# Two expert tables copied into one with 8 KB rows, and one gather per expert in place of two

## The edit

An internal table in DRAM with rows of 8 KB receives U in the left half and V in the right half of each row. SyncE issues 128 copies of 256 rows (1 MB each) on the queue of the weight loads: one after each load from load 16 on, two after each load from MEM (55) to MEM + 22, until all 128 are issued, which is at load 120. GpSimd gathers one 8 KB row per token and item, 256 gathers in all, and waits for all copies before the first. The slots are 14 of 8 KB per partition, 6 open at first and 8 opening with later items. V products follow four items behind, and Gelu and the weights are computed for four items at a time.

```diff
+    both_tables = nc.dram_tensor("both_tables", (16384, 2 * D), F32, kind="Internal").ap()
+    COPIES, COPY_FROM = 128, 16
+    ROWS_PER_COPY = 2 * 16384 // COPIES
...
-    spots = [GS[:, i, :] for i in range(12)]
-    AFTER_OUT = len(spots)
-    spots += [a2(D), LB[:, :, :].rearrange("p a b -> p (a b)"), ar(5120, D)]
-    OVER_W3 = (len(spots) - 1,)
+    spots = [GS[:, 2 * i:2 * i + 2, :].rearrange("p a b -> p (a b)") for i in range(6)]
...
-    spots += [v[:, D * r:D * r + D] for v in QW[:4] for r in range(2)]
+    spots += QW
...
-    LAG = 8
+    LAG = 4
+    BATCHES = 16 // LAG
...
-    OPEN = {s: (0, ("out1", 3 if s in (4, 5, 6, 7) else 4 if s < AFTER_OUT else 2 if s in OVER_W3 else 1))
-            for s in range(EARLY)}
-    for i, j in enumerate((12, 13, 16, 20)):
-        OPEN.update({EARLY + 2 * i + r: (j, ("pq_mm", i + 3)) for r in range(2)})
+    OPEN = {s: (0, ("out1", 3 if s in (2, 3) else 4)) for s in range(EARLY)}
+    OPEN.update({EARLY + i: (j, ("pq_mm", i + 3)) for i, j in enumerate((6, 8, 12, 16, 22, 33, 44, 55))})
...
-                ins = mm(bank[4 + 2 * half + nb], diag[nd % 8], spots[s][:, nb * 512:nb * 512 + 512], lead,
+                ins = mm(bank[4 + 2 * half + nb], diag[nd % 8], spots[s][:, D + nb * 512:D + nb * 512 + 512], lead,
...
-                ins = nc.vector.tensor_tensor_reduce(spots[s], spots[s], xn_ps[n // 8], 1.0, 0.0, ALU.mult, ALU.add,
+                ins = nc.vector.tensor_tensor_reduce(spots[s][:, 0:D], spots[s][:, 0:D], xn_ps[n // 8], 1.0, 0.0, ALU.mult, ALU.add,
...
-                for name, table, row in (("U", A["peer_u_2"][0], j), ("V", A["peer_v_2"][0], j - LAG)):
...
+                    pool.wait_ge(S["both_tables"], 16 * COPIES)
+                    nc.gpsimd.indirect_dma_start(spots[s], None, both_tables, bass.IndirectOffsetOnAxis(
+                        un[m % 3]["idx"][:, j % 16:j % 16 + 1], 0)).then_inc(S["gather%d" % s], 16)
...
+        def copy(i):
+
+            a, rows = i // 2 * ROWS_PER_COPY, ROWS_PER_COPY
+            src = A["peer_v_2" if i % 2 else "peer_u_2"][0]
+            nc.sync.dma_start(both_tables[a:a + rows, D * (i % 2):D * (i % 2) + D], src[a:a + rows, :]).then_inc(S["both_tables"], 16)
...
+        copied = 0
         for n in range(4, len(plan)):
             load(n)
+            for _ in range(2 if MEM <= n < MEM + 23 else 1 if n >= COPY_FROM else 0):
+                if copied < COPIES:
+                    copy(copied)
+                    copied += 1
```

More of the change, by code:

```diff
@@ L378, in body @@
     fills, left, ring = [0] * len(spots), {s: OPEN[s][1] for s in OPEN}, collections.deque()
[L379 to L394, removed]
+    for row in range(256):
+        ring.extendleft(sorted((s for s in OPEN if OPEN[s][0] == row), key=lambda s: (OPEN[s][1][1], s), reverse=True))
+        s = ring[0]
+        ring.rotate(-1)
+        fills[s] += 16
+        slot[row], slot_free[row] = (s, fills[s]), left[s]
+        pe_no[row] = row
+        left[s] = ("v_mm", (row + 2) // 2)
+        if row % 16 == 15:
+            unit_done[row // 16] = (row + 1) // 2
     FINISH = {150: 0, 154: 1, 171: 2, 170: 3}
@@ L1248, in item @@
                 return
-            s, v = slot["V", j - LAG]
+            s, v = slot[j - LAG]
             half, nd = (j - LAG) // 128, pe_no[j - LAG]
@@ L1777, in item @@
                 nd = pe_no[j - LAG]
-                act.wait_ge(S["w"], 2 * m + mk // LAG + 1)
+                act.wait_ge(S["w"], BATCHES * m + mk // LAG + 1)
                 act.wait_ge(pe.own, pe.nth("v_mm", nd // 2 - 3))
@@ L2574, in item @@
             if j < 256:
-                s, v = slot["U", j]
+                s, v = slot[j]
                 dve.wait_ge(S["gather%d" % s], v)
                 dve.wait_ge(act.own, act.nth("xn_out", n // 8 + 1))
-                ins = nc.vector.tensor_tensor_reduce(spots[s], spots[s], xn_ps[n // 8], 1.0, 0.0, ALU.mult, ALU.add,
+                ins = nc.vector.tensor_tensor_reduce(spots[s][:, 0:D], spots[s][:, 0:D], xn_ps[n // 8], 1.0, 0.0, ALU.mult, ALU.add,
                                                      x["a"][:, kk:kk + 1])
@@ L2583, in item @@
                 m, mk = (j - LAG) // 16, (j - LAG) % 16
-                s, v = slot["V", j - LAG]
+                s, v = slot[j - LAG]
                 dve.wait_ge(S["gather%d" % s], v)
-                dve.wait_ge(S["w"], 2 * m + mk // LAG + 1)
+                dve.wait_ge(S["w"], BATCHES * m + mk // LAG + 1)
                 dve.wait_ge(S["v_add"], j - LAG - SHARED[0])
@@ L2589, in item @@
                     dve.wait_ge(dve.own, dve.nth("left_sum", 1))
-                nc.vector.scalar_tensor_tensor(out=H[:, 1, 0:512], in0=spots[s][:, 0:512], scalar=un[m % 3]["w"][:, mk:mk + 1],
+                nc.vector.scalar_tensor_tensor(out=H[:, 1, 0:512], in0=spots[s][:, D:D + 512], scalar=un[m % 3]["w"][:, mk:mk + 1],
                                                in1=H[:, 1, 0:512], op0=ALU.mult, op1=ALU.add).then_inc(S["v_add"], 1)
@@ L2603, in item @@
                 v = slice(LAG * g, LAG * g + LAG)
-                dve.wait_ge(act.own, act.nth("gelu", 2 * n + g + 1))
+                dve.wait_ge(act.own, act.nth("gelu", BATCHES * n + g + 1))
                 nc.vector.scalar_tensor_tensor(out=x["w"][:, v], in0=x["e"][:, v], scalar=x["r"], in1=x["g"][:, v],
@@ L2729, in pool_program @@
             for j in n:
-                for name, table, row in (("U", A["peer_u_2"][0], j), ("V", A["peer_v_2"][0], j - LAG)):
[L2731 to L2735, removed]
+                if j < 256:
+                    m = j // 16
+                    s, _ = slot[j]
+                    who, k = slot_free[j]
                     if who in pe.named:
@@ L2739, in pool_program @@
                         pool.wait_ge(S[who], k)
-                    pool.wait_ge(dve.own, dve.nth("idx", m + 2 if row > 7 else 1))
-                    nc.gpsimd.indirect_dma_start(spots[s], None, table, bass.IndirectOffsetOnAxis(
-                        un[m % 3]["idx"][:, row % 16:row % 16 + 1], 0)).then_inc(S["gather%d" % s], 16)
+                    pool.wait_ge(dve.own, dve.nth("idx", m + 2 if j > 7 else 1))
+                    pool.wait_ge(S["both_tables"], 16 * COPIES)
+                    nc.gpsimd.indirect_dma_start(spots[s], None, both_tables, bass.IndirectOffsetOnAxis(
+                        un[m % 3]["idx"][:, j % 16:j % 16 + 1], 0)).then_inc(S["gather%d" % s], 16)
                 if j == LAG - 1:
```

## The program it belongs to

```python
def peer_layer(h, w_q, keys, u, v):
    ...
    best, pos = lax.top_k(cand, PEER_TOPK)
    idx = jnp.take_along_axis(cidx, pos, axis=-1)
    gates = jax.nn.softmax(best, axis=-1)
    ...
    def expert_block(args):
        ht, it, gt = args
        ue = jnp.take(u, it, axis=0)
        act = jax.nn.gelu(jnp.einsum('tkd,td->tk', ue, ht), approximate=False)
        ve = jnp.take(v, it, axis=0)
        return jnp.einsum('tk,tkd->td', gt * act, ve)
```

## Baseline

| | before |
|---|---|
| profiled execution | 1645.92 us |
| span | 1644.7 us |
| granted TensorE clock, mean | 0.996 |
| PE / DVE / ACT / POOL busy | 90% / 66% / 40% / 33% |
| moved by DMA | 431.87 MB, mean 263 GB/s |
| an item's dot, VectorE | 1217 ns |
| a gather's descriptors, GpSimd | 951 to 952 ns |
| gather, from issue to landing | 12.1 to 13.9 us |
| 1 MB weight load, from issue to landing | 4.8 to 6.1 us, most of them |

### One profiled run, no edit

How to read it: one execution, slowest core, us unless ns; L and a number is a source line. 1 busy time by engine, 2 the same in 40 slices (tenths; PEclk the granted TensorE clock), 3 DMA queues, 4 the chain that set the end, 5 groups by cost and what they waited for, 6 DMA issues and landing times.

```text
span 1644.7 us, 19143 instructions
## 1 busy us (share of the span) xinstructions
PE 1485.0 (90%) x7179; PEld 1057.6 (64%) x7179; DVE 1086.1 (66%) x1972; ACT 656.3 (40%) x1100; POOL 542.7 (33%) x608
## 2 busy tenths in 40 slices
PE   7999999999999999999999999999777777777776
PEld 6888898888889788888899977563222222222222
DVE  5766655578575576666664769666666677766655
ACT  5545443787444455545473523222122222222211
POOL 1000000311000000000010037777777777777772
PEclk9999999999999999999999999999999999999999
DMA  8555545333344455556433489999999999999996
GB/s 281 189 185 184 193 155 186 103 104 128 128 132 163 135 173 192 192 179 198 148 129 129 168 305 396 411 411 412 411 411 412 410 412 411 411 411 411 411 412 271
DMA packets 199942, 431.87 MB, mean 263 GB/s; under 512 B 20773, under 2 KB 114090, under 8 KB 199850
## 3 DMA queue, kind: packets, MB, share of 16 engines
q0 software_dynamic: 73728, 268.47, 40.8%
q1 hardware_dynamic: 123312, 159.66, 29.4%
q10 hardware_dynamic: 2810, 2.52, 0.5%
HBM read 429.55 MB, written 1.05 MB: 262 GB/s over the span
## 4 chain that ended last, share of the span: by engine, by line
PE 53%; POOL 16%; DVE 10%; DMA 8%; issue 7%; ACT 5%; DVEq 1%; ACTq 0%; POOLq 0%
PE ps L431 52%; POOL GS L2741 9%; POOL RAW L2741 6%; DVE WL L1827 3%; DMA RAW<-in_peer_v_dram,AR 3%; ACT WH L1297 2%; DMA GS<-in_peer_v_dram,AR 2%; POOL AR L2741 1%; DMA RAW<-in_peer_u_dram,AR 1%; DMA GS<-in_peer_u_dram,AR 1%; POOL LB L2741 1%; DMA LB<-in_peer_u_dram,AR 1%; DVE XN L1864 1%; DVE H L1869 1%; DVE XX L1883 0%
## 5 line engine op out<-in xcount | busy, mean ns | idle before, releaser
L431 PE MATMUL ps<-XX,WH 128*128 128x256 f32 (+1 forms) x1872 | 466.4, 329 | 8.8 <-DVE XX L1883 5.1
L1827 DVE TENSOR_TENSOR WL<-RAW,WH 128x2048 fp32r<-128x2048 f32 x135 | 309.8, 2295 | 183.7 <-ACT WH L1297 182.7
L431 PE MATMUL ps<-XX,WL 128*128 128x256 f32 x1288 | 363.9, 283 | 0.0
L431 PEld LDWEIGHTS ps<-XX,WH 128*128 128x128 f32 x1872 | 315.8, 191 | 45.5 <-issue 5.3
L431 PE MATMUL ps<-GS,AR 128*128 128x512 f32 x526 | 256.0, 613 | 61.6 <-DMA GS<-in_peer_v_dram,AR 59.0
L1297 ACT ACTIVATE WH<-RAW 128x2048 fp32r<-128x2048 f32 x129 | 247.0, 1915 | 94.0 <-PE ps L431 93.7
L431 PEld LDWEIGHTS ps<-XX,WL 128*128 128x128 f32 x1288 | 246.3, 191 | 0.7
L2631 POOL TENSOR_TENSOR small<-small 128x1 f32<-128x1 f32 x28 | 15.4, 556 | 680.5 <-DVE small L1859 365.8
L431 PEld LDWEIGHTS ps<-GS,AR 128*128 128x128 f32 x526 | 92.1, 190 | 219.0 <-issue 130.2
L2578 DVE CUSTOM_DVE_ANT_0 GS<-GS,ps 128x1024 f32<-128x1024 f32 x135 | 163.9, 1217 | 83.6 <-DMA GS<-in_peer_u_dram,AR 82.1
L431 PE MATMUL ps<-RAW,AR 128*128 128x512 f32 x348 | 170.6, 615 | 42.1 <-DMA RAW<-in_peer_v_dram,AR 42.0
(11 more groups left out here) (376 smaller groups left out, 1920.3 us busy)
## 6 DMA issues: line engine op xcount, KB each, us to landing
RAW<-in_ffn_w_gu_dram SPq DMA_DIRECT2D x44, 1024.0 KB, 5.0
RAW<-in_w_in_dram SPq DMA_DIRECT2D x39, 1024.0 KB, 5.1
RAW<-in_ffn_w_down_dram SPq DMA_DIRECT2D x22, 1024.0 KB, 4.9
RAW<-in_w_out_dram SPq DMA_DIRECT2D x12, 1024.0 KB, 4.8
RAW<-in_xa_wkv_dram SPq DMA_DIRECT2D x8, 1024.0 KB, 5.8
RAW<-in_xa_wq_dram SPq DMA_DIRECT2D x4, 1024.0 KB, 6.1
RAW<-in_xa_wo_dram SPq DMA_DIRECT2D x4, 1024.0 KB, 4.8
RAW<-in_w_peer_q_dram SPq DMA_DIRECT2D x4, 1024.0 KB, 5.8
```

What stands on the lines that cost most here:

```text
L431: return nc.tensor.matmul(out_, lhsT, rhs, start=start, stop=stop, skip_group_check=True)
L1827: nc.vector.tensor_tensor(conv(1, k, kt), v, conv(0, k, kt).bitcast(F32), ALU.subtract).then_inc(S["lo"], 1)
```

## Expected

TensorE was taken to bound the kernel before the gathers, transfers from 1000 to 1600 us. 1647 + 230 (copies) - 20 (larger rows) + 5 (end) = 1862, about 1860 us, range 1620 to 1950.

## Measured

The kernel now needs 2.2% more time.

The kernel now takes 1682.58 us (median of 8 runs, 1679.79 to 1687.92) against 1646.78 us before (8 runs): a ratio of 1.0223, interval 1.021 to 1.0236, 36 us slower. The forecast was 1860 us.

The account below looks back on a forecast made before the run.

Parts of the forecast that it names:

- The copies' price: Weight-load queue: each copied byte read and written within 411 GB/s, 5.1 us per copy, 653 us for all; likeliest loss 230 us.
- The mechanism: Dense part before the gathers: loads queue behind copies, so TensorE starves, as the buffers hide little; likeliest loss 230 us.
- The idle time: From about 75 to 760 us, during loads 16 to 120: transfers idle 349 us, copies needing about 300 us more.
- The larger rows: Gather stage, 1000 to 1600 us: about 36,900 fewer packets at 17 ns, at most 39 us gained, 20 counted.
- The end: Behind the last gather: four dots and their products cost back some 5 us.
- The strongest way to the other side: Copies at 411 GB/s take 326 us, fit 349 us idle; larger rows gain 20 to 30: 1625 us; faster 0.27.
- the forecast's fit over two queues: Two large queues: cost per byte and per packet fitted to 63 ns (1.3 KB) and 146 ns (3.6 KB), about 17 ns per packet.

## Review

### Why the direction was right and the size wrong

**The main cause.** The change costs 36 us (1646.8 to 1682.6), and 31 to 32 of them are the copies where two follow each weight load. Put alone into the old kernel, the 128 copies took it from 1647.0 to 1678.9 us. With all 128 kept but never more than one behind a load, the full change took 1652.0 us, 0.8 us more than with the copies left out (1651.2 us). In the profile TensorE loses nothing from 75 to 330 us, where one copy follows each load (251.88 us busy, as before). It loses 33 us between about 330 and 600 us, in the mixer's output and cross attention, whose loads land 17 to 22 us after issue (medians from 420 to 560 us) in place of about 5. There the transfers are full, at 0.98 to 1.02 of the time. In the 140 us from 420 to 560 us 31 copies and 16 weight loads were issued; at the 2.9 us and 3.2 us that the next point derives these alone need about 141 us. Before the change the same 16 loads were issued within 111 us, from 410 to 521 us, as fast as TensorE consumed them; with two copies behind each they take 134 us, from 423 to 557 us, and with one copy behind each 109 us.

Of the 33.3 us, 22.7 are TensorE waiting and 10.6 are the same matmuls running longer: from 330 us to the end of cross attention's post-norm it was busy 240.6 us in place of 230.0, at a mean granted clock of 0.95 in place of 0.99. The clock was lowest, 0.74, from 540 to 560 us, behind 20 us in which TensorE was busy only 13.4 us.

**The copies' price: the step that failed.** The prediction had a copied byte cross one limit of 411 GB/s twice, hence 5.1 us for a copy of 1 MB, some 300 us more than the idle time, and a likeliest loss of 230 us. Measured, a copy takes 3.2 us of the queue's time at most (888 less 484 us, over 128; 3.0 us with one copy behind each load), and about 2.9 us where copies and loads alternate. That figure is an estimate from the stretch of 75 to 330 us: with the copies the transfers were busy 0.44x255 = 112 us longer and moved 161 GB/s more, 41 MB or 39 copies. A load alone took 3.2 us (484 us for 159.66 MB). Reading and writing do not share the 411 GB/s. From 600 to 760 us of the kernel with one copy behind each load the weight queue moved 55.38 MB, and 27 copies of 1.05 MB were issued; counting those twice, the memory carried 83.7 MB in 160 us, or 523 GB/s. The mechanism, loads queued behind copies and TensorE starved, was right, but it set in only in one stretch of some 270 us, not over the whole 740 us of copying (issued from 84 to 826 us).

The Trainium skill, page "DMA: Bandwidth & Descriptors", section "Latency and other measured facts", gives 214 GB/s per direction as the full rate of copies between HBM tensors, measured with another layout. This case does not bear it out: the 134.2 MB copied in 404 us of the queue are 332 GB/s read and as much written. The measurement decides.

**The idle time.** The prediction set 349 us of idle transfer time from 75 to 760 us against all copies. With the measured 3.0 us a copy the same sum gives 128x3.0 - 349 = 35 us (an estimate), near the 33 us lost: the price was the term that was wrong. What the sum does not say is where the loss arises and what avoids it. A load and two copies need 3.2 + 2x2.9 = 9.0 us of the transfers, where TensorE took a load every 7.4 us (16 within 111 us); with one copy they need 6.1 us. The 200 us ahead of the gathers, busy 0.47 before, took only the last ten copies (0.70 busy). With one copy per load until load 143 they took more (0.93 busy), and TensorE kept 195.5 us of work there.

**The larger rows: right in size, but they bought nothing.** The gain was put at 20 us out of an upper estimate of 39. The gathers went from 411 to 421 GB/s, so their 268.5 MB need 15.6 us less. With the copies left out, and 8 KB rows of U gathered in place of the experts' own rows, the kernel nevertheless takes 1651.2 us, 4.2 us more than before; its steady rate is the same 421 GB/s. Its profile adds up: the first gather is issued 0.9 us later (967.46 to 968.39), the time from there to the last gather's arrival falls by 4.1 us instead of 15.6, and the end grows by 7.5 us. The 11.5 us that are missing lie at the start: from 960 to 1080 us the transfers moved 353 in place of 389 GB/s, 4.3 MB less, which is 10 us at 421 GB/s, with some 9 us in which nothing moved. A slot (the buffer in which a gather lands) now holds U and V until TensorE's product with V, and six slots are open at first instead of 15 smaller ones. Between 960 and 1090 us GpSimd waited 72.6 us for TensorE: by the order in which the kernel hands out its slots 46 us for products with V that free a slot, 15 us for query tiles that open further slots, and 12 us before the first slots open. The kernel before waited 0.3 us for TensorE there, and 12 us for VectorE. That the slots cause the slow start is read from these waits; no run changed the slots alone. The forecast had no term for the start.

**The end.** Four dots and their products behind the last gather were put at 5 us. They took 7.5 us in the kernel without the copies (14.3 us from the last dot's start to the end, against 6.9 us from the start of the last accumulation that waited for V), and 6.9 us in the change as timed.

**The sum again.** In the profiled executions the first gather is 34.8 us late, the gathers take 4.5 us less, and the end 6.9 us more: 37.2 us, the difference of the spans 1681.9 and 1644.7. The strongest way to the other side, copies that fit and a gain of 20 to 30 us, was half right: the copies do fit when spread evenly, and still nothing is gained.

**Left open.** Whether a load in the doubled stretch suffers more from its place behind copies in one queue or from the lack of transfer time was not tried apart. What is shown is that with half the copies there both go away. Nor is it shown how much of the 11 us of slower matmuls would have been lost at full clock: TensorE makes only 8 of the 140 us of the chain that ended last from 420 to 560 us; copy issues and the landing of loads make most of it.

### What to carry to other kernels

Compare, stretch by stretch, the transfer time of a load and the copies behind it with the pace at which the loads are consumed, and use a measured price for a copy. In the doubled stretch the transfers were idle 60% of the time before, yet a load and two copies (9.0 us) did not fit between two loads (7.4 us), and a load and one copy (6.1 us) did. Before making rows larger, count how long a slot is held: halving the packets gave 2.4% of rate in the steady stage, and fewer, longer-held slots and a longer end took all of it. A queue can be full and its loads land twice as late without costing anything, so look for the engine that waits and not for the landing time.

### What the runs showed that was not expected

- Copies from memory to memory run at about the rate of loads (2.9 to 3.2 us for 1 MB, a load alone 3.2 us): with one copy behind each load the core moved 347 GB/s, counted once, with the transfers full (600 to 760 us), where the gathers of 4 KB rows reach 411 GB/s.
- A gathered packet costs about 10 ns beyond its bytes (an estimate). From 1200 to 1400 us the gather queue's mean packet took 1.024x200x16/22555 us = 145 ns with 4 KB rows and 1.012x200x16/11558 us = 280 ns with 8 KB rows, so two small ones take 10 ns more than a large one; the forecast's fit over two queues had given 17 ns.
- The granted TensorE clock fell to 0.94 in the steady gather stage with V products four items behind (1080 to 1580 us), from 0.99 before, and in the kernel without the copies to 0.84 from 1600 to 1645 us, from 0.95: the products now come in bursts of four items, between which TensorE waits up to 4.8 us for ScalarE's diagonal matrices. The levels are 2.4 and 1.2 GHz, and while waiting TensorE ran nothing. It did not limit the steady stage (421 GB/s in the transfers), but the products at the end run longer: the last eight took 5.24 us in the change as timed, 655 ns each at a granted clock of 0.76, against 1.12 us for the last two before, 560 ns each at 1.00.
